# Top-k one-hots in 16 bits, TensorE's 16-bit settling matmul one block later, and the second gate tile split ahead of the norm's factor

## The chip, the cores and the metric

One core of a Trainium2 chip runs the whole kernel. The metric is the device time of one launch in microseconds; lower is better.

## The reference

Two transformer-like blocks on 256 tokens of width 2048, all in float32. The parts that the diff touches are the expert choice of the first block, and in the second block the norm of the output projection with the gate that follows it:

```python
def peer_ffn(xn, w_query, sub_keys, expert_down, expert_up):
    qry = (xt @ w_query).reshape(T, PEER_HEADS, 2, PEER_QDIM // 2)          # 8 heads, 2 x 128
    sc = jnp.einsum('thcd,hckd->thck', qry, sub_keys)                       # 128 keys
    top_s, top_i = lax.top_k(sc, PEER_TOPK)                                 # 16 of 128, twice
    cand_s = (top_s[:, :, 0, :, None] + top_s[:, :, 1, None, :]).reshape(T, PEER_HEADS, 256)
    cand_i = (top_i[:, :, 0, :, None] * 128 + top_i[:, :, 1, None, :]).reshape(T, PEER_HEADS, 256)
    best_s, best_pos = lax.top_k(cand_s, PEER_TOPK)
    idx = jnp.take_along_axis(cand_i, best_pos, axis=-1)
    gates = jax.nn.softmax(best_s, axis=-1)
...
def second_block(...):
    for i in range(2):
        h = rmsnorm(x, g_pre[i])
        u, z = split(h @ w_in[i])
        y = (pool_mixer(u) if i == 0 else rglru(conv(u))) * silu(z)
        o = y @ w_out[i]
        x = x + rmsnorm(o, g_post[i])
        gate = sigmoid(rmsnorm(x, g_ple_in[i]) @ w_ple_gate[i])
        e = p[i] @ w_ple[i]
        x = x + rmsnorm(e * gate, g_ple_out[i])
```

## The kernel before

The weights stream in as tiles of 128x2048 float32, a megabyte each. ScalarE rounds a tile to its high part (WH), VectorE subtracts to get the low part (WL), and TensorE does three matmuls of 128x256 for each of the tile's 16 blocks: high by high, high by low, low by high. Tensor A holds the normed activations, split in the same way. ScalarE and VectorE run two to four tiles ahead of TensorE, and all else that they do (attention, top-k, gates, pooling, recurrence, norms) is put between the splits in program order, so that a long piece of it delays the next split. The top-k runs on VectorE from the query tiles to the 35th tile of the first down stage; from the 21st tile on VectorE also makes the rows of the gate one-hots. At the entry of a gate the order is: last output tile, sum of squares, the factor R (ScalarE's Ln and Exp), residual in six pieces, each split for A on ScalarE and VectorE, with TensorE at the two small `w_ple` tiles in the meantime. `settle` is a matmul of 32 columns in float16, whose result nothing reads, put into the stream of float32 matmuls at the places that SETTLE lists.

Of the kernel before, what the change touches and what calls it, by code (L numbers as in the profile page):

```python
# [8 lines left out]
F16 = mybir.dt.float16  # L9
ALU = mybir.AluOpType  # L10
# [75 lines left out]
def build(nc, d, out):  # L86
# [89 lines left out]
    peer = place["at"]  # L176
    TV = put("TV", [128, 2, 16, 16])
    TI = put("TI", [128, 2, 16, 16], U32)
    TF = put("TF", [128, 16, 16])
    BV = put("BV", [128, 8, 16])  # L180
    BPI = put("BPI", [128, 128], U32)
    BPX = put("BPX", [128, 2, 128], U32)
    BPF = put("BPF", [128, 2, 128])
    CD = put("CD", [128, 16, 16])
    IX = put("IX", [128, 3, 128])
    ES = SP8[:, 0, 0:16]
    IOTA4 = put("IOTA4", [128, 128, NB], F16)
# [1 line left out]
    GTL = put("GTL", [128, T], F16)  # L189
    RE = put("RE", [128, 2, 128, NB], F16)  # L190
    CB = put("CB", [128, 2, 2, NB, 128], F16)
    ROW_H, ROW_L = [None, None], [None, None]
    place["at"] = peer
    ROW_H[1] = put("RH1", [128, 2, 2, 128, NB], F16)
# [235 lines left out]
    def two(names):  # L430
# [24 lines left out]
                                 for s in ("m1", "x1", "mr", "m2", "x2")]  # L455
               + [x for a in range(2) for x in
                                 [("tf", a)]
                                 + [(s, a, "h", h) for h in range(8) for s in ("cd", "m1", "x1", "mr", "m2", "x2")]
                                 + [("p0", a), ("p1", a), ("pf", a)]
                                 + [(s, a, "c", c) for c in range(2) for s in ("eq", "ml", "rd")]  # L460
                                 + [("g1", a), ("es", a), ("er", a), ("g2", a)]])

    topk_at = [C_Q + 5 + i // 2 for i in range(32)] + [C_D0 + 5 + i for i in range(30)]
# [4 lines left out]
    gate_at = [gate_at[q - q % 2] for q in range(NQ)]  # L468

    SETTLE = {C_WO + 4, C_Q + 3, C_D0 + 3, gate_at[1] + 2, gate_at[16] + 1, gate_at[33] + 2, gate_at[48] + 1,  # L470
              gate_at[63] + 1, C_D0 + 69, C_D1 + 2, C_D1 + 4, C_L[0] + 7, C_L[0] + 9, C_L[0] + 24, C_L[0] + 44, C_L[0] + 64, C_G[0] + 7, C_L[1] + 7,
              C_L[1] + 19, C_L[1] + 37, C_L[1] + 55, C_G[1] + 7}
    s_gelu, s_row, s_col = sem("gelu_made"), sem("row_gates_made"), sem("column_onehots_made")
    s_iotas, s_gtl, s_eq = sem("half_iotas_made"), sem("gates_low_made"), sem("row_onehots_made")
# [107 lines left out]
        if need[key]:  # L582
            e.wait_ge(*need[key])

    def settle(e, b):

        return e.matmul(BANK[b][:, T:T + 32], ONES_H[:, 0:128], ONES_H[:, 128:160], start=True, stop=True,
                        skip_group_check=True)

    def tile(e, c, x):  # L590

        wait_bank(e, c)
        e.wait_ge(s_lo, c + 1)
        if c in SETTLE:
            settle(e, bank[c])
        for b in range(16):
            ins = block(e, psum(c), c, b, x, b, b == 0, b == 15)
            if b == 15:
                ins.then_inc(s_used, 1)
            yield b  # L600

    def summed(e, m):
# [277 lines left out]
    def down_pe(e, p):  # L880
        for jj in range(PARTS[p][1]):
            c = C_DOWN[p] + jj
            qs = [q for q in range(NQ) if p == 0 and gate_at[q] == c]
            for b in tile(e, c, A):
                if p == 0 and jj < 2 and b == 7:
                    topk_pe(e, 3, jj)
                for a in range(2):
                    if p == 0 and c == topk_end[a] + 1 and b == (4, 12)[a]:
                        topk_index_pe(e, a)
                if b == 8:  # L890
                    for q in qs:
                        gates_pe(e, q)
                if qs and b == (8 if qs[0] < 16 else 9):
                    settle(e, 4)

    def up_pe(e, p):
# [182 lines left out]
    def hi_to(e, c):  # L1079
        while at_hi["n"] <= min(c, NCH - 1):  # L1080
            hi(e, at_hi["n"])
            at_hi["n"] += 1
# [307 lines left out]
    def act_oproj(e, l):  # L1390
        c0, m = C_O[l], 3 + 4 * l
        for j in range(LEAD[l]):
            hi_to(e, c0 + j + 2)
            if l == 1 and j < len(RECUR_END):
                for x in RECUR_END[j]:
                    recur_act(e, 7, x)
            if j == 3:
                e.wait_ge(s_pt[l], 16)
                if l:
                    e.wait_ge(s_used, C_E[0] + 2)  # L1400
                e.activation(P[:, :, 0, :], PT[:, :, :], ACT.Copy).then_inc(s_ph, 1)
        for i in range(16):
            c = O_END[l][i]
            hi_to(e, c + 2)
            if i < 15:
                e.wait_ge(s_used, c + 1)
            if i == 15:
                hi_to(e, C_G[l])
                e.wait_ge(s_used, c + 1)
            e.activation(OO[:, i, :], psum(("o", l, i)), ACT.Copy, scale=vec("g_post_2", 16 * l + i))  # L1410
            square(e, m, i, psum(("o", l, i)))
        e.preload_act_table_set(SETS["logexp"])
        norm(e, m, loaded=True)

    def e_out(e, l, x):
# [434 lines left out]
    def topk_dve(e):  # L1850
# [20 lines left out]
                    go(e.max_index(i2, m2, v), ("x2", a, hc))  # L1871
                    yield
        for a in range(2):
            EQ = SC[:, a].rearrange("p c k -> p (c k)").rearrange("p (c k) -> p c k", k=16)
            e.wait_ge(TD.sem, TD.at(("g2", 0) if a else ("x2", 1, 15)))
            go(e.tensor_copy(TF[:, :, :], TI[:, a, :, :]), ("tf", a))
            for h in range(8):
                if h:
                    e.wait_ge(TD.sem, TD.at(("x2", a, "h", h - 1)))
                go(e.tensor_tensor(CD[:, :, :], TV[:, a, 2 * h, :].unsqueeze(2).broadcast_to([128, 16, 16]),  # L1880
                                   TV[:, a, 2 * h + 1, :].unsqueeze(1).broadcast_to([128, 16, 16]), ALU.add),
                   ("cd", a, "h", h))
                v = CD[:, :, :].rearrange("p a b -> p (a b)")
                m1, m2 = BV[:, h, 0:8], BV[:, h, 8:16]
                i1, i2 = BPI[:, 16 * h:16 * h + 8], BPI[:, 16 * h + 8:16 * h + 16]
                e.wait_ge(TD.sem, TD.at(("cd", a, "h", h)))
                go(e.max(m1, v), ("m1", a, "h", h))
                e.wait_ge(TD.sem, TD.at(("m1", a, "h", h)))
                go(e.max_index(i1, m1, v), ("x1", a, "h", h))
                e.wait_ge(TD.sem, TD.at(("x1", a, "h", h)))  # L1890
                go(e.match_replace(v, m1, v, NEG), ("mr", a, "h", h))
                e.wait_ge(TD.sem, TD.at(("mr", a, "h", h)))
                go(e.max(m2, v), ("m2", a, "h", h))
                e.wait_ge(TD.sem, TD.at(("m2", a, "h", h)))
                go(e.max_index(i2, m2, v), ("x2", a, "h", h))
                if h < 7:
                    yield
            e.wait_ge(TD.sem, TD.at(("x2", a, "h", 7)))
            go(e.tensor_single_scalar(BPX[:, 0, :], BPI[:, :], 4, ALU.logical_shift_right), ("p0", a))
            go(e.tensor_single_scalar(BPX[:, 1, :], BPI[:, :], 15, ALU.bitwise_and), ("p1", a))  # L1900
            e.wait_ge(TD.sem, TD.at(("p1", a)))
            go(e.tensor_copy(BPF[:, :, :], BPX[:, :, :]), ("pf", a))
            yield
            e.wait_ge(s_const["iota"], 16)
            if a:
                e.wait_ge(TP.sem, TP.at(("tr", 0)))
            for c in range(2):
                e.wait_ge(TD.sem, TD.at(("rd", a, "c", 0) if c else ("pf", a)))
                go(e.tensor_tensor(EQ[:, :, :], BPF[:, c, :].unsqueeze(2).broadcast_to([128, 128, 16]),
                                   IOTA[:, 0:16].unsqueeze(1).broadcast_to([128, 128, 16]), ALU.is_equal),  # L1910
                   ("eq", a, "c", c))
                yield
                e.wait_ge(TD.sem, TD.at(("eq", a, "c", c)))
                for h in range(8):
                    ins = e.tensor_tensor(EQ[:, 16 * h:16 * h + 16, :], EQ[:, 16 * h:16 * h + 16, :],
                                          TF[:, 2 * h + c, :].unsqueeze(1).broadcast_to([128, 16, 16]), ALU.mult)
                go(ins, ("ml", a, "c", c))
                yield
                e.wait_ge(TD.sem, TD.at(("ml", a, "c", c)))
                go(e.tensor_reduce(IX[:, c, :], EQ[:, :, :], AX.X, ALU.add), ("rd", a, "c", c))  # L1920
                if c == 0:
                    yield
            bv = BV[:, :, :]
            G3 = IX[:, 2, :].rearrange("p (h k) -> p h k", h=8)
            go(e.tensor_tensor(G3, bv, BV[:, :, 0:1].broadcast_to([128, 8, 16]), ALU.subtract), ("g1", a))
            yield
            e.wait_ge(TS.sem, TS.at(("ex", a)))
            go(e.tensor_reduce(ES[:, 0:8], G3, AX.X, ALU.add), ("es", a))
            e.wait_ge(TD.sem, TD.at(("es", a)))
            go(e.reciprocal(ES[:, 8:16], ES[:, 0:8]), ("er", a))  # L1930
            e.wait_ge(TD.sem, TD.at(("er", a)))
            go(e.tensor_tensor(G3, G3, ES[:, 8:16].unsqueeze(2).broadcast_to([128, 8, 16]), ALU.mult), ("g2", a))
            yield
# [206 lines left out]
    def dve_ple(e, l):  # L2140
# [11 lines left out]
            for k in range(*PIECES["gate"][x]):  # L2152
                a_low(e, 3 + 2 * l, k, vec("g_ple_in_2", 16 * l + k))

        lo_to(e, C_G[l])
        e.wait_ge(s_r, 2 * (3 + 4 * l) + 2)
        for x in range(6):
            times_r(x)
# [287 lines left out]
```

## Time and profile before

| | before |
|---|---|
| time, median of 3 | 3378.55 us (3374.38 to 3379.66) |
| profiled execution: its time, its span | 3382.89 us, 3381.6 us |
| TensorE matmul busy | 3356.3 us (99%), x29354 |
| VectorE busy | 2289.3 us (68%) |
| ScalarE busy | 1637.2 us (48%) |
| three matmuls of a block, A and WH/WL | 280, 277 and 277 ns each, x5536 |
| split on VectorE, ScalarE (one tile) | 2290 ns, 1915 ns |
| settling matmul | 187 ns mean, x66 |
| TensorE waited for low parts of A | 5.1 us, 4 times, longest 3.2 |
| TensorE waited for low parts of weights WL | 2.6 us, 4 times (1.3 us more at a settling matmul) |
| TensorE waited for low parts of weights WX | 2.1 us, 2 times |
| chain that ended last | PE 92%, DVE 5%, ACT 1%, issue 1% |

Busy counts overlapping matmuls once; the mean of one matmul is its own length, longer than the distance of two starts. The granted clock is 2.4 GHz in all of the 40 slices of the page.

### The profile page before, as it was taken

The numbers are of one execution on the slowest core, as the hardware profiler recorded it, in microseconds if no ns is written. First come the engines' busy times: TensorE is split into PE (matmuls) and PEld (weight loads), VectorE is DVE, ScalarE is ACT, GpSimd is POOL, SyncE is SP. The second block draws the span as 40 slices with busy tenths as digits, with TensorE's granted clock in tenths as the row PEclk, the third lists the DMA queues.
The fourth block names the chain that finished last, engine by engine and source line by source line (L and its number), as shares of the span: only waits on it lengthen the run. The fifth ranks groups of instructions, "written<-read, shape, count | busy, mean of one in ns | idle before, by whom it ended". The sixth has DMA issues, their size and how long they took to land.

```text
span 3381.6 us, 66564 instructions
## 1 busy us (share of the span) xinstructions
PE 3356.3 (99%) x29354; PEld 3328.5 (98%) x29354; DVE 2289.3 (68%) x3025; ACT 1637.2 (48%) x1793; POOL 158.3 (5%) x164
## 2 busy tenths in 40 slices
PE   9999999999999999999999999999999999999999
PEld 9999999999999999999999999999999999999998
DVE  6777679997655555554555587778646777787466
ACT  5555444454444443444443453333345667777455
POOL 0000000364300000000000000000000000000000
PEclk9999999999999999999999999999999999999999
DMA  7435455566676666655666555555554545555543
GB/s 259 155 141 186 175 218 187 187 224 227 234 238 217 220 219 217 215 197 193 207 218 213 205 178 191 196 194 182 198 197 177 190 163 200 200 186 189 207 180 138
DMA packets 125328, 669.45 MB, mean 198 GB/s; under 512 B 11056, under 2 KB 44592, under 8 KB 47344
## 3 DMA queue, kind: packets, MB, share of 16 engines
q1 hardware_dynamic: 88224, 623.44, 51.9%
q10 hardware_dynamic: 36816, 41.75, 3.9%
q8 instruction: 232, 3.80, 0.5%
q14 instruction: 56, 0.46, 0.0%
HBM read 643.39 MB, written 20.97 MB: 196 GB/s over the span
## 4 chain that ended last, share of the span: by engine, by line
PE 92%; DVE 5%; ACT 1%; issue 1%; DMA 0%; ACTq 0%; SPq 0%; DVEq 0%
PE PS L574 30%; PE PS L575 30%; PE PS L576 30%; DVE WL L1582 1%; ACT WH L1071 1%; DVE A L1606 0%; PE PS L875 0%; PE PS L876 0%; DVE WX L1582 0%; PE PS L764 0%; PE PS L749 0%; PE PS L855 0%; DVE OO L2143 0%; DVE XT L2149 0%; PE PS L717 0%
## 5 line engine op out<-in xcount | busy, mean ns | idle before, releaser
L1582 DVE TENSOR_TENSOR WL<-RAW,WH 128x2048 fp32r<-128x2048 f32 x576 | 1318.8, 2290 | 812.8 <-ACT WH L1071 812.3
L574 PE MATMUL PS<-A,WH 128*128 128x256 f32 x5536 | 1547.9, 280 | 9.1 <-DVE A L1606 5.1
L575 PE MATMUL PS<-A,WH 128*128 128x256 f32 x5536 | 1532.9, 277 | 0.0
L576 PE MATMUL PS<-A,WL 128*128 128x256 f32 x5536 | 1532.9, 277 | 0.0
L1071 ACT ACTIVATE WH<-RAW 128x2048 fp32r<-128x2048 f32 x576 | 1102.5, 1915 | 842.9 <-PE PS L576 826.1
L574 PEld LDWEIGHTS PS<-A,WH 128*128 128x128 f32 x5536 | 1042.8, 188 | 15.2 <-issue 7.9
L575 PEld LDWEIGHTS PS<-A,WH 128*128 128x128 f32 x5536 | 1040.5, 188 | 0.5
L576 PEld LDWEIGHTS PS<-A,WL 128*128 128x128 f32 x5536 | 1040.3, 188 | 0.0
L574 PE MATMUL PS<-CO,WH 128*128 128x256 f32 x2048 | 565.2, 276 | 0.0
L575 PE MATMUL PS<-CO,WH 128*128 128x256 f32 x2048 | 565.2, 276 | 0.0
L576 PE MATMUL PS<-CO,WL 128*128 128x256 f32 x2048 | 565.2, 276 | 0.0
L574 PEld LDWEIGHTS PS<-CO,WH 128*128 128x128 f32 x2048 | 384.4, 188 | 0.0
L575 PEld LDWEIGHTS PS<-CO,WH 128*128 128x128 f32 x2048 | 384.4, 188 | 0.0
L576 PEld LDWEIGHTS PS<-CO,WL 128*128 128x128 f32 x2048 | 384.4, 188 | 0.0
L574 PE MATMUL PS<-Y,WH 128*128 128x256 f32 x1152 | 318.4, 276 | 0.0
L575 PE MATMUL PS<-Y,WH 128*128 128x256 f32 x1152 | 318.2, 276 | 0.0
L576 PE MATMUL PS<-Y,WL 128*128 128x256 f32 x1152 | 318.2, 276 | 0.0
L1294 ACT ACTIVATE GA<-TMP 128x256 f32<-128x256 f32 x128 | 53.6, 419 | 394.9 <-DVE TMP L1773 394.9
L574 PEld LDWEIGHTS PS<-Y,WH 128*128 128x128 f32 x1152 | 216.5, 188 | 0.0
L575 PEld LDWEIGHTS PS<-Y,WH 128*128 128x128 f32 x1152 | 216.3, 188 | 0.0
L576 PEld LDWEIGHTS PS<-Y,WL 128*128 128x128 f32 x1152 | 216.3, 188 | 0.0
L1966 POOL TENSOR_SCALAR CB<-IOTA,I2T 128x128 f16<-128x128 f32 x160 | 158.1, 1004 | 752.0 <-ACT GTT L1316 639.0
(313 smaller groups left out, 2904.2 us busy)
## 6 DMA issues: line engine op xcount, KB each, us to landing
RAW<-in_w_in SPq DMA_DIRECT2D x175, 1024.0 KB, 4.8
RAW<-in_peer_down SPq DMA_DIRECT2D x128, 1024.0 KB, 4.8
RAW<-in_peer_up SPq DMA_DIRECT2D x128, 1024.0 KB, 5.4
RAW<-in_w_out SPq DMA_DIRECT2D x80, 1024.0 KB, 4.7
RAW<-in_w_gate SPq DMA_DIRECT2D x32, 1024.0 KB, 4.8
RAW<-in_w_query SPq DMA_DIRECT2D x16, 1024.0 KB, 4.8
gates_away<-XT ACTq DMA_DIRECT2D x16, 1024.0 KB, 4.8
RAW<-in_pool_w SPq DMA_DIRECT2D x16, 1024.0 KB, 4.7
```

Of the source, the lines that this page charges most:

```text
L574: e.matmul(ps, wh, x[:, k, 0, :], start=first, stop=False, skip_group_check=True)
L575: e.matmul(ps, wh, x[:, k, 1, :], start=False, stop=False, skip_group_check=True)
L576: return e.matmul(ps, wl, x[:, k, 0, :], start=False, stop=last, skip_group_check=True)
L1071: e.activation(W_HIGH[c], RAW[:, c % NRAW, :], ACT.Copy).then_inc(s_hi, 1)
L1294: e.activation(GA[:, jj, :], TMP[:, n_gelu[p, jj] % 2, :], ACT.Gelu_apprx_tanh).then_inc(s_gelu, 1)
L1582: e.tensor_tensor(W_LOW[c], RAW[:, c % NRAW, :], W_HIGH[c].bitcast(F32), ALU.subtract).then_inc(s_lo, 1)
L1966: return e.tensor_scalar(CB[:, q // 2 % 2, q % 2, k, :], iota[:, :], I2T[:, tok:tok + 1], None, ALU.is_equal)
```

## The change

Top-k: the table of indices TF becomes float16 and holds both halves; the sums of candidates CD are made for four heads at once, in place of one; the one-hot EQ is float16 in a buffer of its own, its product with the indices is one operation in place of eight, and an added sum of two halves (EF) comes ahead of the reduction, which reads half as many elements. Settling: in a listed tile the small matmul comes behind the first block and no longer ahead of it, and adds to its columns; at the gates it always comes behind block 9; in the pooling stage tile 9 of the list becomes tile 10, and tiles 30, 50 and 70 are added, and tile 8 of the recurrence stage. Gate entries: both parts of the second gate tile are split ahead of the factor R, and ScalarE's table for Ln and Exp is loaded ahead of the wait for the last output tile.

```diff
--- before.py
+++ after.py
@@ -176,12 +176,11 @@
     peer = place["at"]
     TV = put("TV", [128, 2, 16, 16])
     TI = put("TI", [128, 2, 16, 16], U32)
-    TF = put("TF", [128, 16, 16])
+    TF = put("TF", [128, 2, 16, 16], F16)
     BV = put("BV", [128, 8, 16])
     BPI = put("BPI", [128, 128], U32)
     BPX = put("BPX", [128, 2, 128], U32)
     BPF = put("BPF", [128, 2, 128])
-    CD = put("CD", [128, 16, 16])
     IX = put("IX", [128, 3, 128])
     ES = SP8[:, 0, 0:16]
     IOTA4 = put("IOTA4", [128, 128, NB], F16)
@@ -189,6 +188,11 @@
     GTL = put("GTL", [128, T], F16)
     RE = put("RE", [128, 2, 128, NB], F16)
     CB = put("CB", [128, 2, 2, NB, 128], F16)
+    EQ, EF = [], []
+    for a in range(2):
+        place["at"] = base + (56 + 8 * a) * 4 * T
+        EQ.append(put(f"EQ{a}", [128, 8, 16, 16], F16))
+        EF.append(put(f"EF{a}", [128, 128, 8], F16))
     ROW_H, ROW_L = [None, None], [None, None]
     place["at"] = peer
     ROW_H[1] = put("RH1", [128, 2, 2, 128, NB], F16)
@@ -455,9 +459,10 @@
                                  for s in ("m1", "x1", "mr", "m2", "x2")]
                + [x for a in range(2) for x in
                                  [("tf", a)]
-                                 + [(s, a, "h", h) for h in range(8) for s in ("cd", "m1", "x1", "mr", "m2", "x2")]
+                                 + [(s, a, "h", h) for h in range(8) for s in ("cd", "m1", "x1", "mr", "m2", "x2")
+                                    if s != "cd" or h % 4 == 0]
                                  + [("p0", a), ("p1", a), ("pf", a)]
-                                 + [(s, a, "c", c) for c in range(2) for s in ("eq", "ml", "rd")]
+                                 + [(s, a, "c", c) for c in range(2) for s in ("eq", "ml", "ef", "rd")]
                                  + [("g1", a), ("es", a), ("er", a), ("g2", a)]])
 
     topk_at = [C_Q + 5 + i // 2 for i in range(32)] + [C_D0 + 5 + i for i in range(30)]
@@ -468,7 +473,8 @@
     gate_at = [gate_at[q - q % 2] for q in range(NQ)]
 
     SETTLE = {C_WO + 4, C_Q + 3, C_D0 + 3, gate_at[1] + 2, gate_at[16] + 1, gate_at[33] + 2, gate_at[48] + 1,
-              gate_at[63] + 1, C_D0 + 69, C_D1 + 2, C_D1 + 4, C_L[0] + 7, C_L[0] + 9, C_L[0] + 24, C_L[0] + 44, C_L[0] + 64, C_G[0] + 7, C_L[1] + 7,
+              gate_at[63] + 1, C_D0 + 69, C_D1 + 2, C_D1 + 4, C_L[0] + 7, C_L[0] + 10, C_L[0] + 24, C_L[0] + 30, C_L[0] + 44, C_L[0] + 50,
+              C_L[0] + 64, C_L[0] + 70, C_G[0] + 7, C_L[1] + 7, C_L[1] + 8,
               C_L[1] + 19, C_L[1] + 37, C_L[1] + 55, C_G[1] + 7}
     s_gelu, s_row, s_col = sem("gelu_made"), sem("row_gates_made"), sem("column_onehots_made")
     s_iotas, s_gtl, s_eq = sem("half_iotas_made"), sem("gates_low_made"), sem("row_onehots_made")
@@ -582,21 +588,21 @@
         if need[key]:
             e.wait_ge(*need[key])
 
-    def settle(e, b):
-
-        return e.matmul(BANK[b][:, T:T + 32], ONES_H[:, 0:128], ONES_H[:, 128:160], start=True, stop=True,
+    def settle(e, b, start=True):
+
+        return e.matmul(BANK[b][:, T:T + 32], ONES_H[:, 0:128], ONES_H[:, 128:160], start=start, stop=True,
                         skip_group_check=True)
 
     def tile(e, c, x):
 
         wait_bank(e, c)
         e.wait_ge(s_lo, c + 1)
-        if c in SETTLE:
-            settle(e, bank[c])
         for b in range(16):
             ins = block(e, psum(c), c, b, x, b, b == 0, b == 15)
             if b == 15:
                 ins.then_inc(s_used, 1)
+            if c in SETTLE and b == 0:
+                settle(e, bank[c], False)
             yield b
 
     def summed(e, m):
@@ -890,7 +896,7 @@
                 if b == 8:
                     for q in qs:
                         gates_pe(e, q)
-                if qs and b == (8 if qs[0] < 16 else 9):
+                if qs and b == 9:
                     settle(e, 4)
 
     def up_pe(e, p):
@@ -1406,10 +1412,11 @@
                 e.wait_ge(s_used, c + 1)
             if i == 15:
                 hi_to(e, C_G[l])
+                e.preload_act_table_set(SETS["logexp"])
                 e.wait_ge(s_used, c + 1)
             e.activation(OO[:, i, :], psum(("o", l, i)), ACT.Copy, scale=vec("g_post_2", 16 * l + i))
             square(e, m, i, psum(("o", l, i)))
-        e.preload_act_table_set(SETS["logexp"])
+        hi_to(e, C_G[l] + 1)
         norm(e, m, loaded=True)
 
     def e_out(e, l, x):
@@ -1871,19 +1878,21 @@
                     go(e.max_index(i2, m2, v), ("x2", a, hc))
                     yield
         for a in range(2):
-            EQ = SC[:, a].rearrange("p c k -> p (c k)").rearrange("p (c k) -> p c k", k=16)
+            CD = SC[:, a].rearrange("p c k -> p (c k)").rearrange("p (h i j) -> p h i j", h=8, i=16)
+            TVH = TV[:, a].rearrange("p (h c) k -> p h c k", c=2)
+            TFH = TF[:, a].rearrange("p (h c) k -> p h c k", c=2)
+            EQF = EQ[a][:, :, :, :].rearrange("p h s k -> p (h s) k")
             e.wait_ge(TD.sem, TD.at(("g2", 0) if a else ("x2", 1, 15)))
-            go(e.tensor_copy(TF[:, :, :], TI[:, a, :, :]), ("tf", a))
+            go(e.tensor_copy(TF[:, a, :, :], TI[:, a, :, :]), ("tf", a))
             for h in range(8):
-                if h:
-                    e.wait_ge(TD.sem, TD.at(("x2", a, "h", h - 1)))
-                go(e.tensor_tensor(CD[:, :, :], TV[:, a, 2 * h, :].unsqueeze(2).broadcast_to([128, 16, 16]),
-                                   TV[:, a, 2 * h + 1, :].unsqueeze(1).broadcast_to([128, 16, 16]), ALU.add),
-                   ("cd", a, "h", h))
-                v = CD[:, :, :].rearrange("p a b -> p (a b)")
+                if h % 4 == 0:
+                    go(e.tensor_tensor(CD[:, h:h + 4], TVH[:, h:h + 4, 0, :].unsqueeze(3).broadcast_to([128, 4, 16, 16]),
+                                       TVH[:, h:h + 4, 1, :].unsqueeze(2).broadcast_to([128, 4, 16, 16]), ALU.add),
+                       ("cd", a, "h", h))
+                v = CD[:, h].rearrange("p i j -> p (i j)")
                 m1, m2 = BV[:, h, 0:8], BV[:, h, 8:16]
                 i1, i2 = BPI[:, 16 * h:16 * h + 8], BPI[:, 16 * h + 8:16 * h + 16]
-                e.wait_ge(TD.sem, TD.at(("cd", a, "h", h)))
+                e.wait_ge(TD.sem, TD.at(("cd", a, "h", h // 4 * 4)))
                 go(e.max(m1, v), ("m1", a, "h", h))
                 e.wait_ge(TD.sem, TD.at(("m1", a, "h", h)))
                 go(e.max_index(i1, m1, v), ("x1", a, "h", h))
@@ -1906,18 +1915,19 @@
                 e.wait_ge(TP.sem, TP.at(("tr", 0)))
             for c in range(2):
                 e.wait_ge(TD.sem, TD.at(("rd", a, "c", 0) if c else ("pf", a)))
-                go(e.tensor_tensor(EQ[:, :, :], BPF[:, c, :].unsqueeze(2).broadcast_to([128, 128, 16]),
+                go(e.tensor_tensor(EQF, BPF[:, c, :].unsqueeze(2).broadcast_to([128, 128, 16]),
                                    IOTA[:, 0:16].unsqueeze(1).broadcast_to([128, 128, 16]), ALU.is_equal),
                    ("eq", a, "c", c))
                 yield
                 e.wait_ge(TD.sem, TD.at(("eq", a, "c", c)))
-                for h in range(8):
-                    ins = e.tensor_tensor(EQ[:, 16 * h:16 * h + 16, :], EQ[:, 16 * h:16 * h + 16, :],
-                                          TF[:, 2 * h + c, :].unsqueeze(1).broadcast_to([128, 16, 16]), ALU.mult)
-                go(ins, ("ml", a, "c", c))
+                go(e.tensor_tensor(EQ[a][:, :, :, :], EQ[a][:, :, :, :],
+                                   TFH[:, :, c, :].unsqueeze(2).broadcast_to([128, 8, 16, 16]), ALU.mult),
+                   ("ml", a, "c", c))
+                e.wait_ge(TD.sem, TD.at(("ml", a, "c", c)))
+                go(e.tensor_tensor(EF[a][:, :, :], EQF[:, :, 0:8], EQF[:, :, 8:16], ALU.add), ("ef", a, "c", c))
                 yield
-                e.wait_ge(TD.sem, TD.at(("ml", a, "c", c)))
-                go(e.tensor_reduce(IX[:, c, :], EQ[:, :, :], AX.X, ALU.add), ("rd", a, "c", c))
+                e.wait_ge(TD.sem, TD.at(("ef", a, "c", c)))
+                go(e.tensor_reduce(IX[:, c, :], EF[a][:, :, :], AX.X, ALU.add), ("rd", a, "c", c))
                 if c == 0:
                     yield
             bv = BV[:, :, :]
@@ -2152,7 +2162,7 @@
             for k in range(*PIECES["gate"][x]):
                 a_low(e, 3 + 2 * l, k, vec("g_ple_in_2", 16 * l + k))
 
-        lo_to(e, C_G[l])
+        lo_to(e, C_G[l] + 1)
         e.wait_ge(s_r, 2 * (3 + 4 * l) + 2)
         for x in range(6):
             times_r(x)
```

## Rows read from the trace of the kernel before

**Rows 1.** Groups of instructions, VectorE, 365 to 645 us

```profile
L1915 DVE TENSOR_TENSOR GA<-GA,TF 128x256 f32<-128x256 f32 x16 | 5.5, 420 | 0.0
L1920 DVE TENSOR_REDUCE IX<-GA 128x128 f32<-128x2048 f32 x2 | 4.6, 2278 | 0.0
```

**Rows 2.** Windows, TensorE: stretch, its length, PE busy (instructions), clock, DMA share, GB/s

```profile
680.00:720.00 40.00, 38.89 (x356) 1.00 0.58 208
720.00:760.00 40.00, 38.45 (x371) 1.00 0.68 249
...
2014.00:2020.00 6.00, 4.73 (x41) 1.00 0.47 175
2020.00:2026.00 6.00, 6.00 (x53) 1.00 0.63 194
...
2104.00:2110.00 6.00, 6.00 (x56) 1.00 0.52 183
```

**Rows 3.** Timeline, VectorE, at the first gate entry

```profile
2586.04 0.69 DVE L2143 TENSOR_TENSOR OO<-OO,R 128x512 f32<-128x512 f32 x1 [5.01 <-ACT R L1112]
```

## The prediction

> TensorE bounds the kernel: it is busy for 99% of the span, so only its waits and slowed matmuls can be won back. The change touches three kinds.
>
> Top-k: per half of tokens and per table, eight products of 420 ns and a reduction of 2278 ns [rows 1] become one product, one sum and a half reduction in 16 bits. My estimate is 2.5 us saved per pass, 10 us of VectorE over four passes, and 2 us from the candidate sums. Nothing of that counts until 640 us; then VectorE is full with gate rows and TensorE idles 1.1 and 1.55 us in two 40 us stretches [rows 2], with 0.9 us before them. I expect 2.5 of these 3.6 us back.
>
> Settling: in the pooling stage TensorE waits 1.27 us, and the next 66 us hold 53 matmuls in 6 us, against 56 later, behind the next settling matmul [rows 2]: about 4% slow, near 3 us. The settling matmul at tile 9 ran behind that wait and did not prevent it. The one at tile 10 should, for 2.5 us. Tiles 30 and 50 fall where nothing is slow, and tile 8 of the recurrence doesn't go through the function that reads the list, so its slow stretch stays. Added settling costs 0.5 us.
>
> Gate entries: VectorE idles 5.01 us before the factor [rows 3], while TensorE later waits 1.8 us and 1.9 us. One split of 2.29 us moves into that gap. ScalarE's half of it fits only just ahead of Ln, so VectorE's half ends about 1.2 us after the factor; 1.1 us per entry remains, 2.2 us in all.
>
> Sum: 2.5 + 2.5 + 2.2 - 0.5 = 6.7 us, or 3371.9 us.
>
> The strongest way to be slower: settling behind the first block fails where it worked ahead of it, some 150 us more run 4% slow, and the time is 3386 us even with the other gains halved.
>
> I predict 3372 us, with 3363 to 3379 us as range; faster 0.48, same 0.45, slower 0.07.

## The result and the profile after

| | before | after |
|---|---|---|
| time, median of 22 | 3378.72 us (3374.38 to 3384.16) | 3373.76 us (3371.46 to 3374.8) |
| ratio | | 0.9985, 95% interval 0.9979 to 0.9991 |
| profiled execution: time, span | 3382.89, 3381.6 us | 3373.54, 3372.2 us |
| VectorE busy | 2289.3 us | 2278.9 us |
| TensorE waited 640 to 765 us | 3.4 us (WL 2.6, IX 0.8) | 0.5 us |
| TensorE waited at the first gate entry | 1.8 us | 1.9 us |

The kernel is 5.0 us faster by the medians. The two profiled executions lie 9.4 us apart, so nearly half of what the pair of traces shows is not in every execution: the profiled one of before is among its slowest. The after times also scatter less: 3.3 us from lowest to highest, against 9.8 us.

TensorE's waits from 640 to 765 us, before and then after:

```profile
PE PS L574 <- DVE WL L1582: 2.6, 4, 1.0
PE PS L863 <- DVE IX L1932: 0.8, 1, 0.8
```

```profile
PE PS L580 <- DVE WL L1589: 0.5, 2, 0.3
```

After, windows of TensorE (stretch, length, busy and instructions, clock, DMA share, GB/s), which answer to [rows 2]:

```profile
680.00:720.00 40.00, 40.00 (x372) 1.00 0.62 224
720.00:760.00 40.00, 39.76 (x385) 1.00 0.67 244
...
2014.00:2020.00 6.00, 6.00 (x54) 1.00 0.63 233
2020.00:2026.00 6.00, 6.00 (x55) 1.00 0.48 175
...
2104.00:2110.00 6.00, 6.00 (x55) 1.00 0.50 175
```

TensorE's idle time in the gate stretch is nearly gone, and the pooling stretch holds 55 matmuls in 6 us where it held 53. (The windows are cut by time, and the stages lie 4 us earlier after; in the first of the pooling windows, with 54, the blocks are still slow.)

After, groups of instructions on VectorE, 525 to 800 us (both halves of the tokens), which answer to [rows 1]:

```profile
L1918 DVE TENSOR_TENSOR EQ<-BPF,IOTA 128x2048 f16<-128x2048 f32 x4 | 9.2, 2302 | 0.0
L1923 DVE TENSOR_TENSOR EQ<-EQ,TF 128x2048 f16<-128x2048 f16 x4 | 4.9, 1236 | 0.0
L1927 DVE TENSOR_TENSOR EF<-EQ 128x1024 f16<-128x1024 f16 x4 | 2.9, 718 | 0.1
L1930 DVE TENSOR_REDUCE IX<-EF 128x128 f32<-128x1024 f16 x4 | 4.8, 1208 | 0.0
L1889 DVE TENSOR_TENSOR GA<-TV 128x1024 f32<-128x1024 f32 x4 | 4.9, 1216 | 0.0
```

The same groups before, products, reductions and candidate sums:

```profile
L1915 DVE TENSOR_TENSOR GA<-GA,TF 128x256 f32<-128x256 f32 x32 | 11.4, 428 | 0.0
L1920 DVE TENSOR_REDUCE IX<-GA 128x128 f32<-128x2048 f32 x4 | 9.1, 2276 | 0.0
L1880 DVE TENSOR_TENSOR CD<-TV 128x256 f32<-128x256 f32 x16 | 6.9, 433 | 0.0
```

Products and reductions took 11.4 + 9.1 us in this stretch before and take 4.9 + 2.9 + 4.8 us now, 7.9 us less; the candidate sums went from 6.9 to 4.9 us. The comparison, which still reads float32, is no faster for its 16-bit output (2302 ns; 2304 ns before).

After, the timeline of VectorE at the first gate entry, which answers to [rows 3]; the last output tile ended at 2572.93 us here, at 2582.14 us before:

```profile
2575.54 2.29 DVE L1589 TENSOR_TENSOR WX<-RAW,WX 128x2048 fp32r<-128x2048 f32 x1 [3.71 <-ACT WX L1077]
2577.75 0.69 DVE L2153 TENSOR_TENSOR OO<-OO,R 128x512 f32<-128x512 f32 x1
...
2586.34 0.89 DVE L1613 SCALAR_TENSOR_TENSOR A<-XT,VEC,A 128x256 fp32r<-128x256 f32 x2 [1.72 <-ACT A L1105]
```

The same piece before, for which VectorE did not wait:

```profile
2595.31 0.89 DVE L1606 SCALAR_TENSOR_TENSOR A<-XT,VEC,A 128x256 fp32r<-128x256 f32 x2
```

ScalarE, after:

```profile
2582.08 2.04 ACT L1426 ACTIVATE EE<-PS 128x512 f32<-128x512 f32 x4
2583.99 1.93 ACT L1077 ACTIVATE WX<-RAW 128x2048 fp32r<-128x2048 f32 x1
2585.79 0.92 ACT L1105 ACTIVATE A<-XT,VEC 128x256 fp32r<-128x256 f32 x2
```

The split sits in front of the first product by the factor, as meant. That product starts 4.8 us behind the last output tile (2577.75 - 2572.93), where it started 3.9 us behind it, and a new wait of 1.72 us for ScalarE stands further on. Behind that wait the third piece starts 13.4 us behind the last output tile (2586.34 - 2572.93), where it started 13.2 us behind it: the saved split is used up.

The semaphore that TensorE raises at each finished weight tile gives the account of the two traces: its time after less its time before at the end of each stage, in us, so that a minus is a gain.

```
                                            after - before   of it in this stage
first down stage, tile 20                        +0.1
first down stage, tile 44                        -4.0              -4.1
first tile of pooling                            -4.1              -0.1
pooling, tile 24                                 -7.3              -3.2   (2.6 in tiles 12 to 24)
pooling, tile 70                                 -7.1              +0.2
first output tile                                -9.2              -2.1
first gate, tile 5                               -9.6              -0.4
recurrence, first tile                          -10.2              -0.6
second gate, tile 5                              -9.4              +0.8
last tile                                        -9.4               0.0
```

### The profile page after: what moved, and what is told of

The parts are those of the page before. It is cut to its first block, busy times and chain, and to the rows that moved or that the text cites. A ratio compares the mean times of both kernels' runs of the same rounds, so it can differ in the third digit from the quotient of the medians.

```text
span 3372.2 us, 66534 instructions
## 1 busy us (share of the span) xinstructions
PE 3350.5 (99%) x29357; PEld 3322.4 (99%) x29357; DVE 2278.9 (68%) x2989; ACT 1636.1 (49%) x1793; POOL 165.4 (5%) x164
## 4 chain that ended last, share of the span: by engine, by line
PE 91%; DVE 5%; ACT 2%; issue 1%; DMA 0%; ACTq 0%; SPq 0%; DVEq 0%
PE PS L580 30%; PE PS L582 29%; PE PS L581 29%; DVE WL L1589 1%; ACT WH L1077 1%; DVE A L1613 0%; PE PS L881 0%; DVE WX L1589 0%; PE PS L882 0%; PE PS L770 0%; PE PS L755 0%; ACT WX L1077 0%; PE PS L861 0%; DVE OO L2153 0%; DVE XT L2159 0%
## 5 line engine op out<-in xcount | busy, mean ns | idle before, releaser
L1589 DVE TENSOR_TENSOR WL<-RAW,WH 128x2048 fp32r<-128x2048 f32 x576 | 1318.6, 2290 | 815.2 <-ACT WH L1077 814.8
L1976 POOL TENSOR_SCALAR CB<-IOTA,I2T 128x128 f16<-128x128 f32 x160 | 165.2, 1049 | 740.8 <-ACT GTT L1322 639.1
```

The source lines that it names most:

```text
L1589: e.tensor_tensor(W_LOW[c], RAW[:, c % NRAW, :], W_HIGH[c].bitcast(F32), ALU.subtract).then_inc(s_lo, 1)
L1976: return e.tensor_scalar(CB[:, q // 2 % 2, q % 2, k, :], iota[:, :], I2T[:, tok:tok + 1], None, ALU.is_equal)
```

## The experiments

All compare with the kernel before on the same chip. The first four shared their runs of before (33 of them, median 3377.29 us), the last two shared another set (22, median 3379.96 us).

### Top-k alone

```diff
-                for h in range(8):
-                    ins = e.tensor_tensor(EQ[:, 16 * h:16 * h + 16, :], ...)
+                go(e.tensor_tensor(EQ[a][:, :, :, :], ...), ("ml", a, "c", c))
...
```

(with the rest of the top-k part of the diff, and nothing of the others)

> Only the top-k part of the change: float16 one-hots and products, four heads' candidate sums at once; settling and gate entries as before. Theory: the profiles of before and after differ by 4.1 us between tiles 20 and 44 of the first down stage, and that is VectorE's saved time there, so the kernel alone is 3.5 to 4.5 us faster, and TensorE's waits for WL and IX between 640 and 765 us (3.4 us) go down to 0.5 us. Rival: the 4.1 us come from settling behind block 9 at the first gates; then this kernel gains under 1.5 us and the waits stay.

Measured: 3373.52 us, ratio 0.999 (0.9981 to 0.9999), 3.8 us less by the medians. TensorE's waits from 640 to 765 us:

```profile
PE PS L579 <- DVE WL L1587: 1.0, 2, 0.5
```

The waits fall from 3.4 to 1.0 us; I had expected 0.5. Between tiles 20 and 44 of the first down stage the trace gains 4.2 us, and the whole change 4.1 us. In all four traces with the top-k part the gain there is 3.9 to 4.2 us, and in the three without it (settling alone and the two of the gate entries) it lies between 0.0 and 0.2 us. So the rival, settling at the gates, is out. What I had not expected is in the times. Seven lie from 3370.5 to 3375.0 us and four from 3377.3 to 3378.6 us; and in the profiled execution, one of the first seven, pooling runs at the full rate although no settling was changed.

### Settling alone

```diff
+            if c in SETTLE and b == 0:
+                settle(e, bank[c], False)
...
-              ... C_L[0] + 9, C_L[0] + 24, C_L[0] + 44, C_L[0] + 64, ...
+              ... C_L[0] + 10, C_L[0] + 24, C_L[0] + 30, C_L[0] + 44, C_L[0] + 50, C_L[0] + 64, C_L[0] + 70, ...
```

> Only the settling part: the small matmul behind the first block, tile 10 for tile 9, tiles 30, 50, 70 added, block 9 at the gates. Theory: pooling tiles 11 to 23 take 5.44 us each in place of 5.65 us (2.5 us), and the stretch of 5.65 us tiles from pooling tile 71 to the first output tile (2.1 us) is one that comes in some executions only, so the gain in the median is 1 to 3 us, and the times scatter less than before's. Rival: the pooling stretch is also one of chance, and the gain is under 0.5 us.

Measured: 3375.44 us, ratio 0.9995 (0.9986 to 1.0004); 1.9 us less by the medians, which the interval doesn't tell from nothing. The times go from 3374.6 to 3377.6 us, those of before from 3374.1 to 3382.6 us. The slow end is gone, the fast end is where it was. The profiled execution has no slow stretch in pooling, but it doesn't show a cure: the blocks of tile 9, ahead of the small matmul at tile 10, ran at the full rate already. It has none behind tile 7 of the recurrence stage either, where before has one and where the new entry of the list, tile 8, has no effect.

### Gate entries alone

```diff
+                e.preload_act_table_set(SETS["logexp"])
                 e.wait_ge(s_used, c + 1)
...
-        e.preload_act_table_set(SETS["logexp"])
+        hi_to(e, C_G[l] + 1)
         norm(e, m, loaded=True)
...
-        lo_to(e, C_G[l])
+        lo_to(e, C_G[l] + 1)
```

> Only the gate entries: second weight tile split ahead of the factor, table load a tile sooner. Theory: the first product by the factor starts 0.9 us later behind the last output tile (4.8 against 3.9 us), the split that VectorE saves later turns into a wait of 1.7 us for ScalarE's high parts of A, and TensorE's waits stay at 1.1 and 0.8 us: time within 0.5 us of before. Rival, my forecast's term: 1.1 us less waiting at each entry, 2.2 us in all.

Measured: 3380.66 us, ratio 1.0004 (0.9995 to 1.0013). No gain. The profiled execution has the same slow stretches in pooling and in the recurrence stage as that of before, and the same span, 3381.6 us. TensorE's waits at the first entry, and VectorE's new one:

```profile
PE PS L574 <- DVE WX L1583: 1.1, 1, 1.1
PE PS L574 <- DVE A L1607: 0.8, 1, 0.8
```

```profile
2595.00 0.88 DVE L1607 SCALAR_TENSOR_TENSOR A<-XT,VEC,A 128x256 fp32r<-128x256 f32 x2 [1.73 <-ACT A L1099]
```

From the end of the first small `w_ple` tile to the end of the first gate tile it takes 25.95 us at both entries. In the traces without this part it takes 25.7 us, or 26.1 us where slow blocks of TensorE fall into it. So the moved split costs 0.2 us per entry and gains nothing.

### Gate entries with another order on ScalarE

```diff
-        e_out(e, l, 0)
+        e_out(e, l, 0, (0, 1))
         hi_to(e, c0 + 2)
         high(2)
+        e_out(e, l, 0, (2, 3))
         high(3)
```

> The gate entries alone as in the other kernel, and ScalarE evacuates only two of the first four pairs of e ahead of the third piece of A's high parts, the other two behind it. If ScalarE's order is what eats the saved split, VectorE's wait of 1.7 us for that piece falls to 0.7 us, TensorE's waits at each entry fall from 1.9 to 0.9 us, and the kernel is 2 us faster than the one with the entries alone. If the late start behind the factor eats it, both stay as they are there.

Measured: 3374.91 us, ratio 0.9992 (0.9983 to 1.0001). The first lines are TensorE's waits at the first entry, the next one VectorE's wait for ScalarE:

```profile
PE PS L574 <- DVE A L1608: 0.9, 1, 0.9
PE PS L574 <- DVE WX L1584: 0.5, 1, 0.5
```

```profile
2588.60 0.88 DVE L1608 SCALAR_TENSOR_TENSOR A<-XT,VEC,A 128x256 fp32r<-128x256 f32 x2 [0.75 <-ACT A L1099]
```

VectorE's wait falls by 1.0 us, as expected. The listed waits of TensorE fall by 0.5 us only, but from the end of the first small tile to the end of the first gate tile it is 24.98 us, against 25.95 us with the entries alone, 1.0 us less, and the same at the second entry (24.96 against 25.95 us). So about 2 us come back against the kernel with the entries alone, 0.7 us per entry against the 25.7 us of the kernels without the moved split, and ScalarE's order is what ate the saved split. The times don't show this by themselves: the medians differ by 5.8 us, more than this, and the intervals of the two ratios overlap. The two traces differ by 8.0 us, and there the rest is slow stretches, of which this trace has one of over 60 us and that of the entries alone three.

### Top-k with the new list of settling tiles alone

```diff
-              ... C_L[0] + 7, C_L[0] + 9, C_L[0] + 24, C_L[0] + 44, C_L[0] + 64, ...
+              ... C_L[0] + 7, C_L[0] + 10, C_L[0] + 24, C_L[0] + 30, ... C_L[0] + 70, ...
```

> The top-k part and only the new list of settling tiles (10 for 9, and 30, 50, 70); the small matmul still runs ahead of the first block. With the top-k part alone the executions fell into two groups, near 3373 and near 3378 us, and the slower traces show tiles of 5.65 us in place of 5.44 from pooling tile 10 to 23 and from 71 to the first output tile (2.6 + 2.1 us). Theory: slow tiles start at the wait ahead of tile 9 in some executions and last until the next settling matmul, and the tile list is what counts: times near 3373 us, with at most 2 us more in the slower ones. Rival, placement counts: the group near 3378 us stays, some 4 of 10 executions.

### Top-k with the new place of the small matmul alone

```diff
-        if c in SETTLE:
-            settle(e, bank[c])
         for b in range(16):
...
+            if c in SETTLE and b == 0:
+                settle(e, bank[c], False)
```

> The top-k part and only the new place of the small matmul, behind the first block and behind block 9, with the old list (tile 9, no 30, 50, 70). Theory, the list counts: the stretch from tile 71 to the first output tile can still come, and the group near 3375 to 3378 us stays. Rival, the place counts: behind the first block of tile 9 the small matmul follows the wait itself, no stretch starts there, and all times lie near 3373 us.

Measured: with the list 3371.84 us, ratio 0.9977 (0.9967 to 0.9986); with the place 3376.98 us, ratio 0.9986 (0.9977 to 0.9994). With the list ten of eleven executions lie from 3370.4 to 3373.7 us (the eleventh took 4808 us at a mean granted clock of 0.653 of 2.4 GHz, against 0.998 or more in the others; no trace of it was kept); with the place five lie from 3372.3 to 3375.5 us and six from 3377.0 to 3378.9 us. The upper group stays with the place and is gone with the list, on the same chip. The intervals of the two ratios overlap by 0.0009; the two groups are the stronger sign. In the whole change, which has the list too, all of 22 executions lie below 3374.9 us.

Windows of TensorE in the two stretches, before, then with the place, then with the list:

```profile
2040.00:2060.00 20.00, 20.00 (x172) 1.00 0.58 211
2355.00:2375.00 20.00, 20.00 (x172) 1.00 0.62 213
```

```profile
2040.00:2060.00 20.00, 20.00 (x172) 1.00 0.56 193
2355.00:2375.00 20.00, 20.00 (x172) 1.00 0.55 200
```

```profile
2040.00:2060.00 20.00, 20.00 (x179) 1.00 0.60 206
2355.00:2375.00 20.00, 20.00 (x179) 1.00 0.57 206
```

The seven matmuls that 20 us hold less are 4%, with the granted clock at its upper level of 2.4 GHz in all three.

These windows don't show whether the list cured a stretch or none came. The starts of the matmuls do, at tile 9 of pooling, ahead of which TensorE waits for 1.3 us; each number is the distance from the start of one block of three matmuls to the next, in ns. The small matmul lengthens the distances on both sides of it (398 or 440):

```
                       before    in the rest    first three      rest of
                       the wait  of tile 9      of tile 10       tile 10
before                 340       353            353, 354, 353    353
place alone (top-k)    340       353            353, 353, 354    353
whole change           340       353            398, 439, 341    340
list alone (top-k)     340       340            440, 344, 340    340
top-k alone            340       340            340, 340, 340    340
```

The whole change had slow blocks in tile 9, and the small matmul behind the first block of tile 10 ended them. With the place alone the small matmul ran behind the first block of tile 9, just past the wait, and did not end them. The trace with the list alone had no slow blocks in tile 9, so it shows no cure; the one trace that does is that of the whole change.

In the five traces without the new list the two pooling stretches came together (before, gate entries alone, place alone) or not at all (top-k alone, gate entries with another order). Together they cost 5.6 us from the end of tile 8 of pooling to the end of the first output tile (399.4 us with the place, 393.8 us with the top-k alone), about the distance of the two groups of times.

## Why the prediction was right in its direction and range, and wrong in one step

I had forecast 3372 us, 6.7 us less than before, as a sum of three gains and a small cost. Measured were 3373.76 us, 5.0 us less (ratio 0.9985, 0.9979 to 0.9991).

**The main cause of the 5.0 us is the top-k.** With the top-k part alone the kernel took 3373.52 us against 3377.29 us, 3.8 us less (ratio 0.999, 0.9981 to 0.9999), and its trace gains 4.2 us between tiles 20 and 44 of the first down stage, the whole change 4.1 us, and the kernels without it 0.0 to 0.2 us. There VectorE has the gate rows to make besides the top-k, and its splits of weights arrive late. TensorE waited 3.4 us between 640 and 765 us before and 0.5 us after.

**Top-k, right in the mechanism and too small in size.** I had estimated 12 us of VectorE's time saved and 2.5 us of it returned on the end. VectorE's busy time fell by 10.4 us (2289.3 to 2278.9), so the saving was sized too high, and the return, 4.1 us, too low. A pass over one table for half of the tokens saves 2.0 us and not 2.5, because the eight products overlap: I had counted them at their length of 420 ns, but sixteen of them are busy for 5.5 us, 344 ns each. Of the return I had taken back 2.5 of 3.6 us of waiting. In fact 2.9 of the 3.4 us listed as waits went; of the other 1.2 us at least a part is blocks that ran slow between the waits (tile 33 took 5.65 us in place of 5.44 us). The Trainium skill ("VectorE: DVE Perf Modes", "The perf-mode tier table") states that `tensor_tensor` on bf16 data in SBUF runs at twice the rate of float32 and that `tensor_reduce` stays at the plain rate. The traces agree with both, for float16: the product of 2048 elements takes 1236 ns in float16, where a split of 2048 elements in float32 takes 2290 ns, and the reduction takes 1208 ns for 1024 elements of float16, where it took 2276 ns for 2048 of float32, the same per element. The added sum of halves (718 ns) pays because it halves what the reduction reads.

**Settling, right in the mechanism; its size was read from one execution.** I had seen 66 us of pooling with 53 matmuls in 6 us in place of 56, behind a wait, and had expected that the small matmul at tile 10 would end it for 2.5 us. By the starts of its matmuls that stretch is longer, from 2015 to 2100 us, and costs about 3.2 us. The small matmul does end it: in the trace of the whole change the blocks of tile 9 are 353 ns apart behind that wait, and from the third block of tile 10 on 340 ns. In the pair of traces this is worth 2.6 us, and another stretch, from tile 71 of pooling to the first output tile, 2.1 us; two added small matmuls, at tiles 30 and 50, take back 0.3 us. But such a stretch comes in some executions only. With the top-k part alone, its settling untouched, seven of eleven executions lay below 3375.1 us and the profiled one had neither stretch, and four lay above 3377.2 us. With the top-k and the new list of tiles ten executions lay below 3373.8 us; with the top-k and only the new place of the small matmul six of eleven lay from 3377.0 to 3378.9 us. So what this part gains is the slower executions: in the medians it was 1.9 us with the settling part alone, which its interval (0.9986 to 1.0004) doesn't tell from nothing. The way to be slower that I had named, that settling behind the first block fails where settling ahead of it worked, did not come about as a loss: with the top-k and only the new place the kernel took 3376.98 against 3379.96 us, and there is no new long stretch in its trace. The price that I gave it, 3386 us, isn't what its terms add up to either: 150 us that run 4% slow are 6 us, and 3378.55 + 6 + 0.5 with the other gains halved (2.35) is 3382.7 us.

**The untreated stretch stayed in this trace, as I had said, but it too comes in some executions only.** Tile 8 of the recurrence stage is handled by other code than the function that reads the list, so its new entry does nothing. The stretch that begins there (172 matmuls in 20 us) is in the trace before and after. After, and then with the top-k and the new list of tiles:

```profile
2770.00:2790.00 20.00, 20.00 (x172) 1.00 0.55 194
```

```profile
2770.00:2790.00 20.00, 20.00 (x179) 1.00 0.58 197
```

It is missing from the second trace, and from that of the settling part alone, though nothing treats it there. Of the traces of all eight kernels six have it, and in these TensorE pauses for 0.05 to 0.08 us at the first matmul of tile 8; in the two that don't, it doesn't pause. What decides on the pause is open. Between these two traces the stretch is worth 2.1 us, most of the 2.4 us by which their spans differ.

**The gate entries were the step that failed.** I had forecast 2.2 us, because one split of 2.29 us moves into an idle gap of VectorE and ends only 1.2 us behind the factor, so that 1.1 us per entry remained. The split moved as described, and the first product by the factor started 0.9 us later. But the time that VectorE saved further on became a wait of 1.7 us for ScalarE, which, by its program order, copies the results of the small tile (2.04 us) and rounds the next weight tile (1.93 us) ahead of the third piece of the activations. TensorE waited 1.9 us at the first entry after, 1.8 us before. With the entries alone the kernel took 3380.66 us, ratio 1.0004 (0.9995 to 1.0013), and in its trace each entry took 25.95 us, where kernels without this part took 25.7 us: 0.2 us lost in place of 1.1 us gained. When two of ScalarE's four copies were put behind that piece, VectorE's wait fell from 1.73 to 0.75 us and each entry took 25.0 us, 1.0 us less than with the entries alone and 0.7 us less than without this part. I had followed VectorE's chain and not ScalarE's, which runs beside it and is tied to it at each of the six pieces. The table load ahead of the wait gains nothing by itself: before, ScalarE still idled 0.87 us between the load (1.28 us) and the first step of the factor, and the second step starts 3.45 us behind the last output tile after as before. The load's new place makes the room in which ScalarE's split of 1.92 us now runs ahead of the factor. The Trainium skill ("ScalarE: Activation LUTs", "What ACT_TABLE_LOAD costs") states about 1283 ns for a load; the trace agrees.

**The sum.** The top-k brought 1.6 us more than forecast by the traces, the two entries cost about 0.2 us each where 2.2 us of gain were forecast, and the pooling stretch comes in some executions only: the errors cancelled in part, and that the total came within 1.8 us of the forecast is partly luck.

Left open: why a wait starts slow blocks in one execution and not in the next, and whether the small matmul's new place costs or gains anything. The top-k with the new list alone had the best ratio of all, 0.9977 against 0.9985 for the whole change, but the two never ran in the same comparison and their intervals overlap; its trace is also one of the two without the stretch of the recurrence stage. Nor was it tried whether the entry at tile 70 is needed: three traces with it have no stretch there, of the five without it three have one and two have none.

## What to carry to other kernels

Where one engine is full and feeds the bottleneck, much of the time taken from it there comes back (4.1 us of the 5.7 us that the top-k takes less on VectorE behind tile 20 of the down stage; the 4.5 us less ahead of it bring nothing), so size such a gain by all the waits of that stage, and take an operation's cost from the busy time of its group and not from its length. Where two engines hand pieces to each other, moving work off one may buy nothing until the order on the other is moved too, as here; follow both chains before the gain is put into a sum. And when executions of one kernel scatter by more than the gain, find out in more than one trace whether the stretch that the change is to cure is always there.

## What the runs showed of the hardware

- In a stream of float32 matmuls (128x128 by 128x256) the starts are 113 ns apart, 340 ns for three; behind a wait or a pause of TensorE they can stay at 118 ns, 353 ns for three, for tens of microseconds, at a granted clock of 2.4 GHz throughout. A tile of 16 blocks takes 5.65 us then in place of 5.44 us.
- Each stretch of this kind of over 60 us, in the traces of all eight kernels, ended at the next small float16 matmul, up to 15 tiles on. That matmul costs 0.15 us (a tile with it takes 5.59 us). At tile 9 of pooling, right behind the wait, it neither prevented nor ended the stretch, ahead of the first block (before) or behind it (with the top-k and only the new place of the small matmul); one tile later it ended it (whole change, one trace).
- The same wait of about 1.3 us ahead of tile 9 of pooling started slow blocks in some traces and none in others, with the same instructions: in the kernel with the gate entries alone it did, and in the one whose only further difference is ScalarE's order at the gates, which come later, it did not.
- On VectorE a float16 result gains nothing where an input is float32: the comparison of 2048 elements took 2302 ns with it and 2304 ns with a float32 result. With all operands in float16 the product of 2048 elements took 1236 ns.
